# Fewer idle TensorE products around the first token chunks of an expert stage, and chunk 1 turned after expert 0's up products

## The chip, the cores and the metric

The kernel runs on one core of one Trainium2 chip. The metric is the time of one execution in microseconds (us) of device time. Names of engines: PE is TensorE, DVE is VectorE, ACT is ScalarE, POOL is GpSimd and SP is SyncE, which only issues DMAs here.

## The reference

The reference is a decoder trunk of two layers on 512 tokens of width 1024, all in float32. Each layer has a token mixer (layer 0 a sparse attention called NSA, layer 1 a latent attention called MLA) and then a mixture of 64 experts. The change lies in the mixture, which both layers have:

```python
def hier_moe(x2, w_group, b_group, w_expert, b_expert, w_gate, w_up, w_down):
    g_prob = softmax(x2 @ w_group + b_group)              # 8 groups
    grp = argmax(g_prob); g_w = g_prob[grp]
    e_logits = (x2 @ w_expert + b_expert)[grp]            # 8 experts of that group
    top_p, top_i = top_k(softmax(e_logits), 2)
    weights = g_w * top_p / sum(top_p)
    # tokens sorted by expert, padded to blocks of one expert each
    ys = (silu(xb @ w_gate[e]) * (xb @ w_up[e])) @ w_down[e]   # per block
    return sum over a token's two experts of weights * ys
```

Every token goes to two experts, so there are 1024 pairs of token and expert; each expert has a gate and an up matrix of 1024 x 256 and a down matrix of 256 x 1024.

## The kernel before

**The stages.** Four stages follow each other: NSA, the experts of layer 0, MLA, the experts of layer 1. Each engine has one instruction stream written out by hand, and semaphores tie the streams. What follows holds for each of the two expert stages, l = 0 and l = 1.

**Routing and inversion.** DVE picks each token's two experts, PE counts them (`count_tile`), and DVE computes every pair's place in the order sorted by expert. PE then inverts that order with eight small products of one-hot matrices (line 1231, "the inversion"). DVE turns the result into a list of token numbers, and POOL gathers the tokens' rows from DRAM by it in eight indirect DMAs, one for each chunk of 128 pairs (line 751, semaphores `rows_landed[0]` to `rows_landed[7]`). After that POOL issues the small loads at lines 757 and 707 to 709.

**Turning the chunks.** The products need the rows with features on the partitions. `turn_chunk(c)` on PE makes 16 transposes of a landed chunk (line 1269) and the last of them raises `chunk_turned`. ACT (line 902) and DVE (line 1973) each copy half of the chunk from PSUM to SBUF (`chunk_half`). Chunk c from 2 on also waits until chunk c - 2 was copied, as two chunks fill the four PSUM banks there are.

**An expert.** DVE takes the expert's 64 rows and multiplies them by the norm's gains (`first_block`, line 1965; tile `sb_x_block`, semaphore `block_ready`). PE makes the gate and up products (`up`, line 1173). ACT makes silu of the gate half (`gate`, line 894), DVE multiplies with the up half (`join_hidden`, line 1947), PE turns the result (`turn_hidden`, line 1248), ACT copies it (line 898), and PE makes the down products (`finish`, line 1182). Expert 0 needs chunk 0 alone; the block of expert 1 is taken when chunks 0 to 4 are copied, those of experts 2 and 3 when all eight are.

**The weights.** SP streams the experts' weights (3 MB each) through a ring of seven slots. The gate and up part of slot 0 is loaded again as soon as expert 0's up products are done; later loads wait likewise for the up or down products of earlier experts.

**Idle products.** `keep_busy(n)` makes n products of the identity with itself into a PSUM bank that nobody reads (line 1225). Each is 128 x 128 by 128 x 512 in float32, and appears in the trace as two records. There are four beside the last logits, four behind the last `count_tile`, eight behind the inversion and three behind the turn of chunk 1.

**The order of the first chunks on the other engines.** ACT: copies of chunks 0 and 1, silu of expert 0, copy of chunk 2, copy of the turned hidden rows, copies of chunks 3 and 4, silu of expert 1. DVE: copy of chunk 0, block of expert 0, copy of chunk 1, four small operations on the routing weights (`share_weights`, lines 1881 to 1884), `join_hidden` of expert 0, copies of chunks 2 to 4, block of expert 1.

Of the kernel before, what the change touches and what calls it, by code (L numbers as in the profile page):

```python
# [122 lines left out]
def build(nc, a, out, stages):  # L123
    with ExitStack() as ctx:
# [73 lines left out]
        def slot(l, u):  # L198
            return places(l, u).rearrange("p (i n) -> p i n", i=3)

        def xs_in(c):
            return xsT[:, c * P:(c + 1) * P, :].rearrange("p n k -> p (n k)")
# [954 lines left out]
        def _(pe):  # L1157
# [11 lines left out]
            def expert(weights, x_rows, bank):  # L1169

                for k in range(KD):
                    for j in range(2):
                        last = nc.tensor.matmul(  # L1173
                            ps[j * BLOCK:(j + 1) * BLOCK, bank, 0:2 * P].rearrange("p (g n) -> p g n", g=2), x_rows[:, :, k],
                            weights[:, 0:2, k * FF + j * P:k * FF + (j + 1) * P],
                            start=(k == 0), stop=(k == KD - 1))
                return last
# [45 lines left out]
            def keep_busy(n):  # L1223
                for _ in range(n):
                    nc.tensor.matmul(ps[:, 1, :].rearrange("p (i n) -> p i n", i=4), ident[:, :],
                                     ident[:, :].unsqueeze(1).to_broadcast([P, 4, P]), start=True, stop=True)

            def moe_pe(l):
# [2 lines left out]
                    last = nc.tensor.matmul(ps[:, 0, 0:CHUNKS], low_hot[:, c, :], high_hot[:, c, :],  # L1231
                                            start=(c == 0), stop=(c == TOPK * TILES - 1))
                last.then_inc(inverted, 1)
                keep_busy(8)
                base = l * EXPERTS
                def loads(u):
                    return l * len(range(u, EXPERTS, SLOTS))


                def up(n, c, turn):  # L1240
                    u = c % SLOTS
                    pe.wait_ge(block_ready, n + (base + 1))
                    pe.wait_ge(weights_loaded[u], (turn + (loads(u) + (PARTS[u] - 1) * (l + 1) + 1)) * 16)
                    expert(slot(l, u), x_block[:, c % 2], UP_BANKS[c % 2]).then_inc(up_done, 1)
# [16 lines left out]
                def turn_chunk(c):  # L1261
                    pe.wait_ge(rows_landed[c], 32 * l + 16)
                    if c >= 2:
                        pe.wait_ge(xsT_act, l * CHUNKS + c - 1)
                        pe.wait_ge(xsT_dve, l * CHUNKS + c - 1)
                    for k in range(KD):
                        for half in range(2):
                            part = slice(half * BLOCK, (half + 1) * BLOCK)
                            last = nc.tensor.transpose(
                                ps[:, CHUNK_BANK + 2 * (c % 2) + half, :].rearrange("p (n k) -> p k n", k=KD)[:, k, :],  # L1270
                                xs_in(c)[part].rearrange("p (m k) -> p k m", k=KD)[:, k, :], ident[part, part])
                    last.then_inc(chunk_turned, 1)

                turn_chunk(0)
                turn_chunk(1)
                keep_busy(3)
                up(0, 0, 0)
                turn_chunk(2)
                turn_hidden(0)
                turn_chunk(3)  # L1280
# [465 lines left out]
            for ph in range(PHASES):  # L1746
                if ph in stages:
                    if ph == 0:
                        nsa_pe()
                    if ph == 2:  # L1750
                        mla_pe()
                    if ph % 2 == 1:
                        moe_pe(ph // 2)
# [761 lines left out]
```

## Time and profile before

| | us |
|---|---|
| median of 3 runs | 1631.13 |
| lowest and highest run | 1629.96 and 1631.48 |
| the profiled execution's own time | 1633.28 |
| its span, first to last instruction | 1631.5 |
| PE busy, share of the span | 1447.4, 89% |
| mean granted TensorE clock | 0.996 of full speed |

The time of an execution is 1.8 us longer than the span of the instructions in it. PE's busy time counts idle products too, and is an average over stages with different limits.

### The profile page before, as it was taken

To read this page: it belongs to the slowest core of one execution; us is meant where nothing else is said; L and a number is where in the kernel's file an instruction comes from. 1 tells how busy PE (TensorE), PEld (TensorE's weight loads), DVE (VectorE), ACT (ScalarE), POOL (GpSimd) and SP (SyncE) were. 2 spreads that over 40 slices of the span, in tenths; PEclk is the share of its full clock that TensorE was granted. 3 is DMA by queue.
4 is the path that set the end of the run, shared out by engine and by line. 5 is a ranking of instruction groups with operands and counts; after the bars stand their busy time and mean duration, and the time that the engine had idled before them with its cause. 6 is when DMAs were issued, how large, how long until landed. Compare 5 with 4: busy or idle time off the path is not lost.

```text
span 1631.5 us, 24179 instructions
## 1 busy us (share of the span) xinstructions
PE 1447.4 (89%) x8991; PEld 903.8 (55%) x8991; DVE 605.4 (37%) x1517; ACT 341.0 (21%) x983; POOL 245.7 (15%) x290
## 2 busy tenths in 40 slices
PE   8999999999999988787878999999999977777785
PEld 3655466655566655454555555655666655555453
DVE  2145677752532221222213556423522222222225
ACT  2122377741110000000001345412100000000000
POOL 1122100000211111111112233000211111111112
PEclk9999999999999999999999999999999999999998
DMA  7115140026689999999999501473899999999997
GB/s 289 51 52 206 52 155 1 2 115 235 246 340 428 429 429 429 429 430 429 429 429 422 201 1 78 181 297 116 334 390 428 429 429 427 429 431 429 429 430 296
DMA packets 44373, 480.67 MB, mean 295 GB/s; under 512 B 11034, under 2 KB 11562, under 8 KB 24656
## 3 DMA queue, kind: packets, MB, share of 16 engines
q1 hardware_dynamic: 28144, 450.17, 65.9%
q0 software_dynamic: 15008, 25.37, 4.4%
q10 hardware_dynamic: 1152, 4.19, 0.6%
q8 instruction: 45, 0.74, 0.2%
q14 instruction: 24, 0.20, 0.0%
HBM read 461.33 MB, written 47.19 MB: 312 GB/s over the span
## 4 chain that ended last, share of the span: by engine, by line
PE 58%; DMA 32%; DVE 6%; issue 2%; ACT 1%; DVEq 0%; another core or an unknown queue 0%; POOL 0%; SPq 0%
DMA sb_arena<-moe_w 32%; PE ps L1173 12%; PE ps L1368 7%; PE ps L1583 7%; PE ps L1182 6%; PE ps L1689 2%; PE ps L1719 2%; PE ps L1704 2%; PE ps L1549 2%; PE ps L1409 2%; PE ps L1437 2%; PE ps L1433 1%; PE ps L1490 1%; PE ps L1520 1%; PE ps L1617 1%
## 5 line engine op out<-in xcount | busy, mean ns | idle before, releaser
L1173 PE MATMUL ps<-sb_arena,sb_x_block 128*64 128x256 f32 x4096 | 472.6, 383 | 91.5 <-DMA sb_arena<-moe_w 88.8
L1173 PEld LDWEIGHTS ps<-sb_arena,sb_x_block 128*64 128x64 f32 x4096 | 419.1, 197 | 198.6 <-issue 130.6
L1182 PE MATMUL ps<-sb_arena,sb_hidden_space 128*64 128x512 f32 x1024 | 247.9, 605 | 44.1 <-ACT sb_hidden_space L898 44.1
L768 POOL DMA_INDIRECT expert_rows<-sb_y_sb,sb_row_now x124 | 132.5, 1069 | 746.5 <-DVE sb_y_sb L1955 642.5
L1954 DVE COPY sb_row_now<-sb_row_of 128x1 uint32 (+1 forms) x124 | 19.1, 154 | 598.2 <-PE ps L1182 588.2
L898 ACT COPY sb_hidden_space<-ps 128x128 f32<-128x128 f32 x128 | 34.2, 267 | 755.8 <-PE ps L1248 755.8
L1182 PEld LDWEIGHTS ps<-sb_arena,sb_hidden_space 128*64 128x64 f32 x1024 | 62.1, 136 | 141.2 <-issue 73.1
L1368 PE MATMUL ps<-sb_sorted_rows,sb_arena 128*128 128x512 f32 x256 | 114.6, 594 | 2.1 <-DVE sb_arena L2199 1.3
L1965 DVE TENSOR_TENSOR sb_x_block<-sb_sorted_rows,sb_moe_gain 128x512 f32<-128x512 f32 x124 | 85.9, 693 | 25.0 <-issue 20.7
L1955 DVE COPY sb_y_sb<-ps 128x512 f32<-128x512 f32 x124 | 84.4, 681 | 0.0
L1368 PEld LDWEIGHTS ps<-sb_sorted_rows,sb_arena 128*128 128x128 f32 x256 | 46.9, 190 | 51.4 <-issue 48.8
L1123 ACT ACTIVATE sb_arena<-ps,sb_n_max_of 128x128 f32<-128x128 f32 (+3 forms) x128 | 66.6, 527 | 13.6 <-DVE sb_n_max_of L2375 13.5
L2375 DVE TENSOR_REDUCE sb_n_max_of<-ps 128x2 f32<-128x256 f32 (+1 forms) x64 | 52.6, 823 | 33.6 <-PE ps L1691 32.1
L1583 PE MATMUL ps<-sb_sorted_rows,sb_arena 128*128 128x512 f32 x128 | 57.1, 595 | 0.0
L1583 PE MATMUL ps<-sb_arena 128*128 128x512 f32 x128 | 57.0, 593 | 0.0
L1704 PE MATMUL ps<-sb_identity,sb_arena 128*128 128x128 f32 x320 | 46.2, 275 | 8.4 <-DVE sb_arena L2385 8.1
L1689 PE MATMUL ps<-sb_arena 64*128 64x128 f32 (+3 forms) x256 | 51.8, 482 | 1.3 <-ACT sb_arena L1071 0.7
L2385 DVE TENSOR_SCALAR sb_arena<-sb_arena,sb_n_weight 128x128 f32<-128x128 f32 (+3 forms) x128 | 51.4, 444 | 2.3
L1135 ACT COPY sb_arena<-ps 128x256 f32<-128x256 f32 (+1 forms) x64 | 44.4, 693 | 30.6 <-PE ps L1704 29.4
L802 POOL TENSOR_SCALAR sb_rstd<-sb_ssq 128x1 f32<-128x1 f32 x6 | 1.9, 310 | 321.1 <-ACT sb_hidden_space L846 321.1
L1719 PE MATMUL ps<-sb_arena 128*64 128x128 f32 x640 | 49.1, 283 | 0.3 <-ACT sb_arena L1135 0.3
L894 ACT ACTIVATE sb_hidden_space<-ps 128x128 f32<-128x128 f32 x128 | 35.9, 280 | 62.6 <-PE ps L1173 59.8
(308 smaller groups left out, 1506.3 us busy)
## 6 DMA issues: line engine op xcount, KB each, us to landing
sb_arena<-moe_w SPq DMA_DIRECT2D x116, 3072.0 KB, 38.2
sb_arena<-moe_w SPq DMA_DIRECT2D x10, 2048.0 KB, 7.4
sb_arena<-moe_w SPq DMA_DIRECT2D x16, 1024.0 KB, 6.0
sb_sorted_rows<-nsa_w_group SPq DMA_DIRECT2D x2, 2048.0 KB, 13.2
sb_arena<-nsa_w_group SPq DMA_DIRECT2D x2, 2048.0 KB, 7.6
sb_sorted_rows<-nsa_w_out SPq DMA_DIRECT2D x1, 4096.0 KB, 13.9
kept_rows<-sb_arena SPq DMA_DIRECT2D x8, 512.0 KB, 4.9
token_rows<-sb_arena ACTq DMA_DIRECT2D x8, 512.0 KB, 2.7
```

The source lines that it names most:

```text
L768: pool.indirect_dma_start(out=ys_dram.rearrange("r (j n) -> (r j) n", j=2), out_offset=bass.IndirectOffsetOnAxis(ap=row_now[:, u:u + 1], a ...
L1123: nc.scalar.activation(n_probs[:, s % 4, r, 0:n], ps[:, score_bank(s) + r, 0:n], ACT.Exp, bias=n_max_of[:, s % 4, r:r + 1], accum_out=n_su ...
L1173: last = nc.tensor.matmul(ps[j * BLOCK:(j + 1) * BLOCK, bank, 0:2 * P].rearrange("p (g n) -> p g n", g=2), x_rows[:, :, k], weights[:, 0:2 ...
L1182: last = nc.tensor.matmul(ps[j * BLOCK:(j + 1) * BLOCK, 2, :], hidT[:, c * BLOCK:(c + 1) * BLOCK], weights[:, 2, c * D + j * 512:c * D + ( ...
L1368: last = nc.tensor.matmul(ps[:, 4 + m % OUT_BANKS, :], hT_of[layer][:, k, t * P:(t + 1) * P], w[:, k, half * 512:(half + 1) * 512], start= ...
L1583: last = mm(ps[:, unit_bank(u), :], hT[:, k, t * P:(t + 1) * P], w[:, k, :], start=(k == 0), stop=(k == KD - 1))
L1689: mm(ps[:, bank + r, 0:n], qk_T[rows, g, c, t * P:n], qk_T[rows, g, 2 + kind, 0:n], start=True, stop=False)
L1704: last = nc.tensor.transpose(ps[:, 4 + r, j * P:(j + 1) * P], n_probs[:, s % 4, r, j * P:(j + 1) * P], ident[:, :])
L1719: last = mm(ps[r * DH:(r + 1) * DH, bank, t * P:(t + 1) * P], v_all[:, j, g, kind * DH:(kind + 1) * DH], n_probsT[:, s % 2, r, j * P:(j + ...
L1955: nc.vector.tensor_copy(y_sb[:, u, :], ps[:, 2, :]).then_inc(y_ready, 1)
L1965: return nc.vector.tensor_tensor(x_block[:, buffer].rearrange("p (a b) k -> p b a k", b=DEAL), rows.rearrange("p (b a) k -> p b a k", b=DEAL),
L2375: v.tensor_reduce(n_max_of[:, s % 4, :], ps[:, score_bank(s):score_bank(s) + 2, 0:n], AX, ALU.max, negate=True).then_inc(n_max, 1)
```

## The change

The eight idle products behind the inversion become four. The three behind the turn of chunk 1 become one, and it stands behind the turn of chunk 0. Expert 0's up products come next, and chunk 1 is turned after them.

```diff
                 last.then_inc(inverted, 1)
-                keep_busy(8)
+                keep_busy(4)
...
                 turn_chunk(0)
+                keep_busy(1)
+                up(0, 0, 0)
                 turn_chunk(1)
-                keep_busy(3)
-                up(0, 0, 0)
                 turn_chunk(2)
                 turn_hidden(0)
                 turn_chunk(3)
```

On PE the order changes at this place in each layer; this is layer 0's piece of the difference (layer 1's is the same). L1225 is an idle product, L1231 the inversion, L1269 a transpose of a chunk (16 to a chunk), L1173 expert 0's up products, L1248 `turn_hidden(0)`:

```order
 L1231 MATMUL ps<-sb_sorted_rows 128x8 x8
-L1225 MATMUL ps<-sb_identity 128x512 x8
+L1225 MATMUL ps<-sb_identity 128x512 x4
+L1269 MATMUL ps<-sb_identity,sb_sorted_rows 128x64 x16
+L1225 MATMUL ps<-sb_identity 128x512
+L1173 MATMUL ps<-sb_arena,sb_x_block 64x256 x16
 L1269 MATMUL ps<-sb_identity,sb_sorted_rows 128x64 x32
-L1225 MATMUL ps<-sb_identity 128x512 x3
-L1173 MATMUL ps<-sb_arena,sb_x_block 64x256 x16
-L1269 MATMUL ps<-sb_identity,sb_sorted_rows 128x64 x16
 L1248 MATMUL ps<-sb_identity,sb_hidden_space 128x128
```

Before, two chunks stood ahead of the up products and one between them and `turn_hidden(0)`; now it is one ahead and two between.

The streams of DVE, ACT, POOL and SP are the same as before. These are DVE's rows at that place, from the copy of chunk 0 on; L1881 to L1884 are `share_weights` and L1947 is `join_hidden` of expert 0:

```order
L1973 COPY sb_sorted_rows<-ps 128x512 [waits chunk_turned,tables_ready]
L1965 TENSOR_TENSOR sb_x_block<-sb_sorted_rows,sb_moe_gain 128x4x16x8 [waits xsT_dve,xsT_act]
L1973 COPY sb_sorted_rows<-ps 128x512 [waits chunk_turned]
L1881 TENSOR_REDUCE sb_w_work<-sb_y_sb 128x4 [waits group_exp]
L1882 SCALAR_TENSOR_TENSOR sb_w_work<-sb_w_work 128x4 [waits dve_step]
L1883 RECIPROCAL sb_wt<-sb_w_work 128x4 [waits dve_step]
L1884 TENSOR_TENSOR sb_wt<-sb_wt,sb_w_work 128x4 [waits dve_step]
L1947 TENSOR_TENSOR sb_hidden_space<-sb_hidden_space,ps 128x128 [waits silu_done,dve_step]
L1973 COPY sb_sorted_rows<-ps 128x512 [waits chunk_turned] x3
```

Nothing moved here, but the second L1973 waits for chunk 1, which PE now turns after the up products, and the rows from L1881 to L1947 stand behind it.

## Rows read from the trace of the kernel before

**Rows 1.** The page's part 4: shares of the chain that ended last.

```profile
PE 58%; DMA 32%; DVE 6%; issue 2%; ACT 1%; DVEq 0%; another core or an unknown queue 0%; POOL 0%; SPq 0%
```

**Rows 2.** Stretches: length, busy time of five engines, clock, DMA share, GB/s.

```profile
486.00:489.00 3.00, 3.00 (x28) 2.63 (x26) 1.60 (x4) 0.00 (x0) 0.76 (x1) 1.00 0.69 187
489.00:530.00 41.00, 38.51 (x281) 26.04 (x279) 10.82 (x28) 3.52 (x14) 6.75 (x7) 1.00 1.01 431
...
1200.00:1203.00 3.00, 3.00 (x30) 2.61 (x28) 1.64 (x4) 0.00 (x0) 0.42 (x1) 1.00 0.66 189
```

**Rows 3.** Timeline of PE, layer 0: start, length, line, operation, records, [idle before <-releaser].

```profile
433.44 7.11 PE L1225 MATMUL ps<-sb_identity 128*128 128x512 f32 x16
440.49 1.10 PE L1269 MATMUL ps<-sb_identity,sb_sorted_rows 64*128 64x64 f32 x16
441.93 1.10 PE L1269 MATMUL ps<-sb_identity,sb_sorted_rows 64*128 64x64 f32 x16 [0.35 <-issue]
442.96 2.84 PE L1225 MATMUL ps<-sb_identity 128*128 128x512 f32 x6
445.83 3.74 PE L1173 MATMUL ps<-sb_arena,sb_x_block 128*64 128x256 f32 x32
449.50 1.10 PE L1269 MATMUL ps<-sb_identity,sb_sorted_rows 64*128 64x64 f32 x16
450.52 0.33 PE L1248 MATMUL ps<-sb_identity,sb_hidden_space 128*128 128x128 f32 x1
...
455.38 3.74 PE L1173 MATMUL ps<-sb_arena,sb_x_block 128*64 128x256 f32 x32 [0.74 <-DVE sb_x_block L1965]
```

**Rows 4.** Timeline of ACT, layer 0.

```profile
444.22 0.59 ACT L902 COPY sb_sorted_rows<-ps 128x512 f32<-128x512 f32 x1 [8.90 <-PE ps L1269]
...
449.61 0.28 ACT L894 ACTIVATE sb_hidden_space<-ps 128x128 f32<-128x128 f32 x1 [3.27 <-PE ps L1173]
450.63 0.59 ACT L902 COPY sb_sorted_rows<-ps 128x512 f32<-128x512 f32 x1 [0.74 <-PE ps L1269]
```

**Rows 5.** Timeline of DVE, layer 0.

```profile
445.08 0.69 DVE L1965 TENSOR_TENSOR sb_x_block<-sb_sorted_rows,sb_moe_gain 128x512 f32<-128x512 f32 x1
445.76 0.69 DVE L1973 COPY sb_sorted_rows<-ps 128x512 f32<-128x512 f32 x1
...
446.99 0.16 DVE L1884 TENSOR_TENSOR sb_wt<-sb_wt,sb_w_work 128x4 f32<-128x4 f32 x1
449.99 0.29 DVE L1947 TENSOR_TENSOR sb_hidden_space<-sb_hidden_space,ps 128x128 f32<-128x128 f32 x1 [2.84 <-ACT sb_hidden_space L894]
...
452.80 0.69 DVE L1973 COPY sb_sorted_rows<-ps 128x512 f32<-128x512 f32 x1 [0.19 <-PE ps L1269]
```

**Rows 6.** Timeline of layer 1, PE and ACT at the same place.

```profile
1147.87 7.11 PE L1225 MATMUL ps<-sb_identity 128*128 128x512 f32 x16
...
1154.92 1.98 PE L1269 MATMUL ps<-sb_identity,sb_sorted_rows 64*128 64x64 f32 x32
...
1158.68 0.59 ACT L902 COPY sb_sorted_rows<-ps 128x512 f32<-128x512 f32 x1 [8.93 <-remote]
```

**Rows 7.** POOL's gathers: chunk 0, the end of all eight, issue to landing (min/median/max).

```profile
434.19 1.12 POOL L751 DMA_INDIRECT sb_sorted_rows<-token_rows,sb_token_of  x1 [10.90 <-DVE sb_token_of L1847]
...
444.07 1.10 POOL L757 DMA_DIRECT2D sb_extra_t<-sb_extra_i  x2
...
DMA to landing us min/median/max: 5.7/6.1/6.4
```

**Rows 8.** Stretches around two pauses of PE: columns as in rows 2.

```profile
901.50:903.30 1.80, 0.00 (x0) 0.00 (x0) 1.76 (x3) 1.80 (x4) 1.23 (x1) 1.00 1.03 388
1002.60:1006.03 3.43, 1.70 (x16) 1.31 (x15) 3.10 (x11) 1.44 (x7) 1.60 (x2) 1.00 0.02 5
1006.03:1009.44 3.41, 3.41 (x13) 1.93 (x12) 1.54 (x7) 1.46 (x7) 0.00 (x0) 0.50 0.00 0
```

## The prediction

> **What bounds the kernel now.** I began with the shares of the chain that ended last: PE 58%, DMA 32% [rows 1]. The DMA share is the experts' weights. The next question was where the experts' stage passes from the one to the other, and the stretches tell it: from 489 to 530 us the DMA engines move 431 GB/s at a share of 1.01, and just ahead, from 486 to 489, they move only 187 GB/s; in layer 1 the last such hole is at 1200 to 1203 with 189 GB/s [rows 2]. Up to these holes the weights' queue runs dry now and then, because a load waits for PE to free a slot; behind them it is never empty. So a shift of PE's stream ahead of the hole moves the end of the whole stage by the same amount, and a shift in one layer adds to that in the other. The change stands some 50 us ahead of the hole in both layers, so it counts in full, twice.
>
> Then I read PE, ACT and DVE around the place, in order of time. PE runs the eight idle products from 433.44, turns chunk 0 at 440.49 and chunk 1 at 441.93, runs the three idle products from 442.96 and begins expert 0's up products at 445.83 [rows 3]. PE is hardly ever idle there, but the up products don't wait for PE: they wait for DVE's block, made at 445.08 and done at 445.77 [rows 5], and that waits for the copies of chunk 0, which begin at 444.22 on ACT [rows 4]. Here is the oddity on which the change hangs. The 16 transposes of chunk 0 begin at 440.49 and take 1.10 us, yet the copy begins 3.73 us after their start. Chunk 2's transposes begin at 449.50 and its copy at 450.63, 1.13 us after [rows 3, 4]. Chunk 0's signal is thus 2.60 us later than the usual. In layer 1 it is the same: from 1154.92 to 1158.68 is 3.76 us [rows 6], 2.63 us over the usual. I call this the lateness. No row names its cause.
>
> **The change, step by step, per layer.**
>
> *Four idle products less behind the inversion.* The sixteen records take 7.11 us [rows 3], so four products are 3.56 us. They end at about 437.0, and PE is then free for chunk 0; but the rows must have landed. Chunk 0's gather is issued at 434.19 and landings take 5.7 to 6.4 us [rows 7], so it lands between 439.9 and 440.6, against the 440.49 at which it was turned before. The gain is 0 to 0.6 us; I take 0.3, near the median of 6.1 us. The rest of the 3.56 us becomes a pause of PE.
>
> *The lateness.* What it becomes no row can tell. If it comes from the products queued around the turn, it shrinks with them: eight become four ahead, eleven become five in all. If it doesn't, it stays. The bounds are 0 and 2.6 us that are left; I take half, as half of the products ahead are gone: a gain of 1.3 us.
>
> *One idle product behind chunk 0 instead of three behind chunk 1.* A product is 0.9 us (2.84 us for three [rows 3]). It runs after the transposes, while ACT and DVE copy and make the block; from the start of the copy to the end of the block are 1.55 us (444.22 to 445.77). So it costs nothing. Without that cover it would cost at most its 0.9 us.
>
> *Chunk 1 turned behind the up products.* Before, its copies and DVE's `share_weights` ran under the up products: DVE's copy from 445.76, the last small operation done at 447.15, which is 1.39 us [rows 5]. Now all that comes after the up products, and `join_hidden` of expert 0 is queued behind it on DVE. I count from the moment the up products' signal starts silu, 449.61 before [rows 4]. The first chunk turned after it is copied 1.02 us later (450.63). That is now chunk 1, so DVE's queue frees 1.39 us after that, and `join_hidden` takes 0.29 us [rows 5]; with some 0.1 us for two signals the hidden rows can be turned 2.8 us after the up products. Before it was at 450.52, 0.91 us after [rows 3]. Behind `turn_hidden` stand chunks 3 and 4; chunk 4's copy at 452.80 leads to expert 1's block, and that to its up products at 455.38, which waited for it then too (0.74 us idle) [rows 3, 5]. So everything from `turn_hidden(0)` on comes 1.9 us later, measured from expert 0's up products. On PE alone the moved transposes cost 1.0 us, which is the lower bound; PE then pauses about a microsecond for DVE. ACT holds silu of expert 0 back too, behind its copy of chunk 1, but ends before DVE. SP's first reload of slot 0 moves with expert 0's up products; it matters less, since the queue has holes behind it anyway. POOL's stream is not touched.
>
> *The clock.* From about 437 to 440 PE now pauses, and between the product and the up products it pauses again. At 1002.60 to 1006.03 PE was busy 1.70 of 3.43 us and in the next 3.41 us the granted clock was 0.50, which is the 1.2 GHz level; a pause of 1.80 us at 901.5 passed at 1.00 [rows 8]. A stretch at half clock filled with work on the path costs half of it, 1.7 us; if it falls mostly on the pauses it costs little. I take 0.4 us per layer, and keep 0 and 1.7 as bounds.
>
> Sum per layer: -0.3 - 1.3 + 0 + 1.9 + 0.4 = +0.7 us; both layers: +1.4 us. On the profiled execution that is a span of 1632.9 instead of 1631.5 and a time of 1634.7 instead of 1633.28; the profile is 2.15 us above the median, so for the median 1631.13 + 1.4 = **1632.5 us**.
>
> **A rule weighed against the trace.** The Trainium skill ("TensorE: Matmul & The Clock Gate", section "Why this matters for your kernels") advises against pauses of PE between bursts of products, because the array falls back to half rate. By it the change takes away just what kept the rate up, and the clock term would be 1.7 us in each layer, the sum +4.0 us. The rows say both: one pause passed without harm, one stretch didn't.
>
> **The rivals.**
>
> *The lateness stays.* It could be a fixed time, or belong to something that the change doesn't touch: POOL's gathers end at 444.07, just before the copy at 444.22 [rows 4, 7]. For it speaks that it is the same in both layers to 0.03 us; against it that every other chunk is copied at once. If it stays whole, the terms are -0.3 + 1.9 + 0.4 per layer, in both +4.0 us: 1635.1 us. If the signal is even tied to the gathers' end, the 0.3 is gone too: +4.6, 1635.7 us. This is slower. It decides once more than 2.2 of the 2.6 us are left, for then the sum passes 3.26 us (0.2%).
>
> *The clock falls in both layers* and expert 0's up products run at half rate. For it speaks the pause of 3 us, longer than the one that passed; against it the product still there and the transposes. With the lateness halved: 2 x (-0.3 - 1.3 + 1.9 + 1.7) = +4.0 us, 1635.1 us.
>
> *The lateness vanishes* and the clock holds: 2 x (-0.3 - 2.6 + 1.9) = -2.0 us, 1629.1 us. For it speaks that no chunk turned without eight idle products ahead of it is late at all. With the earliest landing (0.6 us) it is -2.6 us. So a gain over 3.26 us needs the moved chunk to cost less than I worked out as well, nearer to its 1.0 us.
>
> **How the numbers follow.** A measurement of this kernel can tell about 0.2%, 3.26 us, from no change. Chances: the forecast with a lateness between the ends 0.50; the lateness stays 0.22; the clock falls 0.18; the lateness vanishes 0.10. Slower by over 0.2%: 0.18 of the second, 0.13 of the third and 0.03 of the first, 0.34 together. Faster by over 0.2%: 0.04, half of the last case's good end. The rest, 0.62, is within 0.2%. The range runs from the vanished lateness, 1629.0, to the two slower cases with something of each, 1636.5; about 1 in 10 is left out above and less below.
>
> **What would show it.** In the profile after, per layer: PE pauses for about 3 us between the four products and chunk 0's transposes, which start 6.4 to 7.1 us after the first product. The time from those to ACT's copy, 3.73 us before, tells the lateness: near 2.4 is my forecast, 1.1 the vanished one, 3.7 the one that stays. From expert 0's silu to `turn_hidden` should be 2.8 us, with PE waiting for DVE's line 1947. The granted clock between 437 and 450 should be 1.00; 0.50 over the up products is the clock rival. The hole in the weights' stream should still be there before the queue fills. I am wrong if expert 1's up products move by another amount than the end of the stage does, or if DVE's small operations find another place to hide.

## The result and the profile after

The changed kernel takes 1637.51 us, median of 6 runs (1634.06 to 1639.59), against 1631.35 us (1629.96 to 1634.22) before: a ratio of 1.0037, with a 95% interval of 1.0027 to 1.0047. It's slower by 6.2 us, and the prediction (1632.5 us, at most 1636.5) was wrong. The profiled execution took 1639.59 us, its span is 1637.8 us, 6.3 us longer than before. It is the longest of the six, as the profiled execution before lies 1.9 us above its median, and its mean granted clock is 0.989 where the other five have 0.991 to 0.994.

PE in layer 0, after (columns as in [rows 3], to which these lines answer):

```profile
433.00 3.68 PE L1225 MATMUL ps<-sb_identity 128*128 128x512 f32 x8
439.27 1.15 PE L1269 MATMUL ps<-sb_identity,sb_sorted_rows 64*128 64x64 f32 x16 [2.59 <-DMA sb_sorted_rows<-token_rows,sb_token_of]
440.35 2.07 PE L1225 MATMUL ps<-sb_identity 128*128 128x512 f32 x2
444.57 5.88 PE L1173 MATMUL ps<-sb_arena,sb_x_block 128*64 128x256 f32 x32 [2.15 <-issue]
450.39 1.98 PE L1269 MATMUL ps<-sb_identity,sb_sorted_rows 64*128 64x64 f32 x32
453.30 0.33 PE L1248 MATMUL ps<-sb_identity,sb_hidden_space 128*128 128x128 f32 x1 [0.93 <-DVE sb_hidden_space L1947]
453.56 1.98 PE L1269 MATMUL ps<-sb_identity,sb_sorted_rows 64*128 64x64 f32 x32
455.47 1.94 PE L1182 MATMUL ps<-sb_arena,sb_hidden_space 128*64 128x512 f32 x8
```

ACT's copies of chunks 0 and 1 there (compare [rows 4]):

```profile
442.96 0.59 ACT L902 COPY sb_sorted_rows<-ps 128x512 f32<-128x512 f32 x1 [8.08 <-issue]
451.53 0.59 ACT L902 COPY sb_sorted_rows<-ps 128x512 f32<-128x512 f32 x1 [7.98 <-PE ps L1269]
```

PE in layer 1 (compare [rows 6]):

```profile
1157.22 1.10 PE L1269 MATMUL ps<-sb_identity,sb_sorted_rows 64*128 64x64 f32 x16 [2.46 <-DMA sb_sorted_rows<-token_rows,sb_token_of]
...
1161.94 5.61 PE L1173 MATMUL ps<-sb_arena,sb_x_block 128*64 128x256 f32 x32 [2.37 <-DVE sb_x_block L1965]
...
1172.55 3.58 PE L1182 MATMUL ps<-sb_arena,sb_hidden_space 128*64 128x512 f32 x8
```

ACT's copy of chunk 0 in layer 1:

```profile
1160.33 0.59 ACT L902 COPY sb_sorted_rows<-ps 128x512 f32<-128x512 f32 x1 [7.37 <-remote]
```

The granted clock at these places, and the last hole of the weights' stream in layer 0 (columns as in [rows 2]):

```profile
438.84:449.08 10.24, 7.66 (x40) 4.04 (x42) 2.36 (x7) 0.59 (x1) 6.50 (x9) 0.50 0.94 360
1159.05:1165.88 6.83, 4.46 (x21) 2.25 (x22) 1.38 (x2) 0.59 (x1) 3.14 (x5) 0.50 0.99 373
1172.71:1176.12 3.41, 3.41 (x10) 0.98 (x10) 1.34 (x2) 0.54 (x1) 0.00 (x0) 0.50 0.42 180
...
489.00:492.00 3.00, 3.00 (x30) 2.82 (x28) 1.60 (x4) 0.00 (x0) 0.97 (x1) 1.00 0.83 237
```

Read the lines against the forecast's signs. The pause ahead of chunk 0 is there (2.59 us). From chunk 0's transposes to its copy are still 3.69 us in layer 0 (442.96 less 439.27) and 3.11 in layer 1: most of the lateness stayed. So PE pauses a second time, 2.15 us, before the up products, and those run at the 1.2 GHz level and take 5.88 and 5.61 us, where 3.74 were needed before. The stretches at half clock begin ahead of that second pause: at 438.84 in layer 0, within the pause ahead of chunk 0, and at 1159.05 in layer 1, 0.5 us before the idle product ends. In layer 1 the clock falls once more, over the down products (3.58 us against 1.94 in layer 0). From the up products' end to `turn_hidden(0)` it's 2.85 us, as worked out. The hole in the stream stands one stretch of 3 us later than in [rows 2], and the end of the stage moves with it.

Set against the first idle product, which begins at 433.44 and 1147.87 before and at 433.00 and 1151.08 after, the shift of expert 1's up products divides like this (us):

| step | predicted | layer 0 | layer 1 |
|---|---|---|---|
| chunk 0's turn begins | -0.3 | -0.78 | -0.91 |
| lateness of its signal | -1.3 | -0.04 | -0.65 |
| moved chunk (up products' end to `turn_hidden`) | +1.9 | +1.90 | +1.88 |
| clock: up products | +0.4 | +2.14 | +1.87 |
| clock: down products | in the above | 0 | +0.96 |
| sum | +0.7 | +3.2 | +3.15 |

The two sums make 6.4 us, and the span grew by 6.3.

### The profile page after: what moved, and what is told of

The parts are those of the page before. It is cut to its first block, busy times and chain, and to the rows that moved or that the text cites. A ratio compares the mean times of both kernels' runs of the same rounds, so it can differ in the third digit from the quotient of the medians.

```text
span 1637.8 us, 24131 instructions
## 1 busy us (share of the span) xinstructions
PE 1444.1 (88%) x8967; PEld 900.8 (55%) x8967; DVE 605.4 (37%) x1517; ACT 340.9 (21%) x983; POOL 246.3 (15%) x290
## 4 chain that ended last, share of the span: by engine, by line
PE 58%; DMA 32%; DVE 6%; issue 2%; ACT 1%; DVEq 0%; POOL 0%; another core or an unknown queue 0%; SPq 0%
DMA sb_arena<-moe_w 32%; PE ps L1173 12%; PE ps L1368 7%; PE ps L1583 7%; PE ps L1182 6%; PE ps L1689 2%; PE ps L1719 2%; PE ps L1704 2%; PE ps L1549 2%; PE ps L1409 2%; PE ps L1437 2%; PE ps L1433 1%; PE ps L1490 1%; PE ps L1520 1%; PE ps L1617 1%
## 5 line engine op out<-in xcount | busy, mean ns | idle before, releaser
L1173 PE MATMUL ps<-sb_arena,sb_x_block 128*64 128x256 f32 x4096 | 476.8, 386 | 94.9 <-DMA sb_arena<-moe_w 88.6
L1173 PEld LDWEIGHTS ps<-sb_arena,sb_x_block 128*64 128x64 f32 x4096 | 420.0, 198 | 206.8 <-issue 138.9
```

The lines of the kernel that those rows point to most:

```text
L1173: last = nc.tensor.matmul(ps[j * BLOCK:(j + 1) * BLOCK, bank, 0:2 * P].rearrange("p (g n) -> p g n", g=2), x_rows[:, :, k], weights[:, 0:2 ...
```

## The experiments

My theory after the result: the lateness is a property of POOL's gathers, not of idle products, and as long as it stays, thinner cover leaves PE pausing and its clock falls. The rivals: the products ahead of or behind chunk 0 cause the lateness; or the moved chunk costs more than I had worked out. Below, "late" is the time from chunk 0's first transpose to ACT's copy (1.1 us is usual), and times in a kernel are counted from the first idle product behind the inversion. Where a kernel adds or drops a line or two, the line numbers behind them move by as much. A kernel of several runs is compared with the kernel before as it was measured beside it (1631.45, 1631.08 or 1631.49 us).

**e1_counts**: only the first count of the change.

```diff
-                keep_busy(8)
+                keep_busy(4)
```

> The kernel before with one edit: four idle products behind the inversion instead of eight; chunk 1 still turned ahead of expert 0's up products, three idle products behind it. Pause theory (the loss of the change is the moved chunk, 1.9 us per layer, plus half clock, some 2 us per layer, less the 0.8 us by which chunk 0 is turned earlier): the pause of 2.6 us ahead of chunk 0 is here too, so the clock falls here too and expert 0's up products take 5 to 6 us instead of 3.74; per layer +2.0 - 0.8, in all +1 to +3 us. Order theory (the loss is in the moved chunk alone, the half clock happens to lie there): within 0.1% of before or up to 1.6 us faster. Products theory of the late signal of chunk 0 (it comes from the products queued ahead of it): the copy of chunk 0 begins near 2.4 us after its first transpose instead of 3.73, and the kernel is faster by 2 us and more where the clock holds.

Measured: 1631.69 us against 1631.45, ratio 1.0002 (0.9993 to 1.0011). Late by 2.76 us in layer 0 and 4.22 us in layer 1 (3.73 and 3.76 before), so four products fewer ahead don't shorten it in both layers. The pause ahead of chunk 0 did bring half clock, but over the three idle products, not over the up products:

```profile
442.11 4.44 PE L1225 MATMUL ps<-sb_identity 128*128 128x512 f32 x6
446.48 3.74 PE L1173 MATMUL ps<-sb_arena,sb_x_block 128*64 128x256 f32 x32
```

PE at 442.11 takes 4.44 us for what takes 2.84 in [rows 3]. The idle products bore the slow stretch and passed on a part: the up products start 1.1 us later than before in layer 0 and 0.5 us in layer 1, at full pace. So the pause theory, which wanted up products of 5 to 6 us and 1 to 3 us more time, missed both.

**e2_order**: only the order, with all idle products kept.

```diff
                 turn_chunk(0)
-                turn_chunk(1)
                 keep_busy(3)
                 up(0, 0, 0)
+                turn_chunk(1)
```

> The kernel before with the order alone changed: eight idle products behind the inversion, chunk 0, three idle products, expert 0's up products, then chunk 1. Pause theory: no pause ahead of chunk 0, so the granted clock stays 1.00 at least until expert 0's up products are done, which take 3.7 us; from their end to the turn of expert 0's hidden rows 2.85 us instead of 0.95; in all +3.8 us, ratio 1.0023, some 2.4 us better than the changed kernel. Order theory: the whole +6 us stands here. Signal of chunk 0: late by 2.6 us as before if neither chunk 1 nor what stands behind it causes it, less if chunk 1's turn does.

Measured: 1634.31 us, ratio 1.0021 (1.0012 to 1.0030). Late 3.60 and 3.61 us, up products 3.74 us long in both layers, from their end to `turn_hidden(0)` 2.83 us; expert 1's up products come 1.75 and 1.87 us later than before. By the rows the order alone costs per layer what the prediction said. The time rose by 2.9 us, and the 3.8 expected lie within the interval. In layer 1 the clock fell to half once, for 3.4 us behind the up products, though all idle products were kept (the down products took 2.50 us instead of 1.94). Chunk 1's turn has no part in the lateness.

**e3_none_behind**: before without the three products behind chunk 1.

```diff
-                keep_busy(3)
```

> The kernel before without the three idle products behind chunk 1. Products theory, its part on the products behind the turn: chunk 0's signal loses its 2.6 us, expert 0's up products begin 2.6 us earlier, in all -5 us. Rival (the lateness isn't from products behind): chunk 0's copy still begins 3.7 us after its first transpose and the time is that of before; PE pauses some 2.8 us ahead of the up products, and if that lets the clock fall, they take 5 to 6 us and the time is +2 to +4 us.

Measured: 1635.13 us, ratio 1.0021 (1.0012 to 1.0030). Late 3.63 and 3.62 us: the products behind don't cause it either. They were cover for the clock. Expert 0's up products on PE in layer 0, without them:

```profile
444.38 5.03 PE L1173 MATMUL ps<-sb_arena,sb_x_block 128*64 128x256 f32 x32 [3.06 <-DVE sb_x_block L1964]
```

The stretch of half clock over them (columns as in [rows 2]):

```profile
443.74:447.15 3.41, 2.77 (x14) 1.63 (x16) 1.84 (x6) 0.58 (x1) 1.69 (x4) 0.50 1.03 409
```

The up products take 5.03 us (5.42 in layer 1). By the medians the three parts of the change cost 0.2 (e1), 2.9 (e2) and 3.7 us (this one, which leaves no product where the change leaves one): 6.8 together, each known to about 1.5 us, against 6.2 for the whole. The products behind the turn, which I had costed at nothing, are as dear as the moved chunk.

**e4_gather_held**: before, with POOL holding the gathers of chunks 2 to 7 until expert 0's block is made.

```diff
                 for c in range(CHUNKS):
+                    if c == 2:
+                        pool.wait_ge(block_ready, base + 1)
                     pool.indirect_dma_start(
```

> The kernel before, but POOL issues the gathers of chunks 2 to 7 only once expert 0's block is made. Gather theory of the late signal (chunk 0 is turned while the gathers of later chunks run, every chunk that is on time is turned after them): chunk 0's copy begins 1.1 us after its first transpose and expert 0's up products begin 2.6 us earlier. Rival (a fixed time, or the products ahead): 3.7 us as before. The time itself gets longer in both, because chunk 4 lands some 8 us later than before and expert 1's block needs it: +5 to +16 us; the run is for the signal, not for the time.

Measured: 1634.46 us, ratio 1.0018 (1.0009 to 1.0027). That is 3.0 us longer, less than the 5 to 16 expected; expert 1's up products come 1.35 and 1.22 us later than before. But chunks 0 and 1 are on time. ACT's copies:

```profile
440.99 0.59 ACT L904 COPY sb_sorted_rows<-ps 128x512 f32<-128x512 f32 x1 [6.31 <-PE ps L1271]
441.91 0.59 ACT L904 COPY sb_sorted_rows<-ps 128x512 f32<-128x512 f32 x1 [0.34 <-PE ps L1271]
449.85 0.28 ACT L896 ACTIVATE sb_hidden_space<-ps 128x128 f32<-128x128 f32 x1 [7.35 <-remote]
451.39 0.58 ACT L904 COPY sb_sorted_rows<-ps 128x512 f32<-128x512 f32 x1 [1.26 <-remote]
```

Chunk 0's transposes begin at 439.85, so it's late 1.14 us, the usual. Chunk 2 (transposes from 448.24) is now the one turned under the gathers, and its copy comes 3.15 us after. The lateness went where the gathers went. Even the up products, whose recorded end is 448.31, release silu only at 449.85, 1.5 us behind; before it was 0.04 us ([rows 3, 4]).

**e5_thirteen**: thirteen idle products instead of eight, so that POOL has issued everything when chunk 0 is turned.

```diff
-                keep_busy(8)
+                keep_busy(13)
```

> The kernel before with thirteen idle products behind the inversion instead of eight, so that chunk 0 is turned about 11.6 us after the first of them: POOL has issued its last gather by then (10.6 us), but the gathers' rows are still landing (to about 16.6 us). If POOL's issuing makes the signal of the transposes late (theory 'issue'), chunk 0's copy begins 1.1 to 1.2 us after its first transpose; if the rows in flight do (rival 'data'), 2.5 us or more after. The time itself is worse by some 8 us in either case (about 4 us per layer).

Measured: 1638.45 us in one run. The turns of chunks 0 and 1 on PE:

```profile
443.93 1.98 PE L1269 MATMUL ps<-sb_identity,sb_sorted_rows 64*128 64x64 f32 x32
```

ACT's copy of chunk 0:

```profile
445.06 0.58 ACT L902 COPY sb_sorted_rows<-ps 128x512 f32<-128x512 f32 x1 [10.59 <-PE ps L1269]
```

The stretch of the turn, with the DMA share and GB/s as its last columns:

```profile
443.90:446.00 2.10, 2.10 (x34) 2.01 (x34) 0.76 (x2) 0.64 (x2) 2.03 (x4) 1.00 1.02 412
```

Late 1.13 us, with the DMA engines still moving 412 GB/s. So it's POOL's issuing of gathers; rows that land alone don't delay PE. Nor do the small plain loads, which POOL was issuing at that very time (busy 2.03 of the 2.10 us).

**e6_hold_four**: before, with a shorter hold and one product behind chunk 1.

```diff
+                    if c == 4:
+                        pool.wait_ge(chunk_turned, l * CHUNKS + 1)
                     pool.indirect_dma_start(
...
-                keep_busy(3)
+                keep_busy(1)
```

> The kernel before with POOL holding the gathers of chunks 4 to 7 until chunk 0 is turned, and one idle product behind chunk 1 instead of three. POOL stands still from about 5.6 us behind the first idle product until chunk 0's signal, while the rows of chunks 1 to 3 are still landing. Theory 'issue': chunk 0's copy 1.1 us after its first transpose, at 8.2; expert 0's up products at 10.0 instead of 12.4, expert 1's at about 19.3 instead of 21.9, 2.5 us earlier per layer: about 1626.5 us. Rival 'data': copy still about 10.7, gathers of chunks 4 to 7 later by that, expert 1's up products near 22: about 1631.5 us or slower.

Measured: 1628.04 us against 1631.08, ratio 0.9982 (0.9973 to 0.9991): faster than both kernels. Late 1.14 us in both layers, expert 0's up products at 10.18 and 10.01 instead of 12.4, expert 1's at 19.79 and 19.48 instead of 21.94 and 21.68. PE in layer 0, with no pause and the clock at 1.00:

```profile
439.93 2.14 PE L1271 MATMUL ps<-sb_identity,sb_sorted_rows 64*128 64x64 f32 x32
442.00 1.12 PE L1227 MATMUL ps<-sb_identity 128*128 128x512 f32 x2
443.06 3.74 PE L1175 MATMUL ps<-sb_arena,sb_x_block 128*64 128x256 f32 x32
```

The two shifts make 4.3 us and the time fell by 3.0, less than the 4.6 expected. In this profiled execution the lead of layer 0 is gone by the end of the stage, that of layer 1 is not: by PE's timeline `turn_hidden` of the 64th expert stands at 460.94 us in layer 0, where it was at 460.92 before, and at 458.88 in layer 1, where it was at 460.82. That the weights' stream takes the lead back is likely but not shown; in e11_hold_seven's profile both layers keep most of it (458.79 and 458.96).

**e7_queue**: e2_order, with chunk 1's copies moved behind expert 0's silu (ACT) and `join_hidden` (DVE). ACT's part:

```diff
                 chunk_half(0)
-                chunk_half(1)
                 gate(base, 0)
+                chunk_half(1)
                 chunk_half(2)
```

> The kernel e2_order (eight products, chunk 0, three products, expert 0's up products, chunk 1), with chunk 1's copies on ACT and DVE moved behind silu and join_hidden of expert 0. My step of the prediction (DVE's queue holds turn_hidden(0) back) says that turn_hidden(0) comes 2.0 us after the up products instead of 2.83, since PE's own turns of chunks 1 and 2 then bind it, and expert 1's up products 0.8 us earlier per layer: about 1632.7 us. Rival: PE and the copies of chunks 1 to 4 bind expert 1's block whatever the queue, no change from e2_order's 1634.3 us.

Measured: 1632.61 us, ratio 1.0009 (1.0000 to 1.0018): 1.5 us above the kernel before, where e2_order was 2.9 above. The two intervals overlap, so the rows carry the reading. From the up products' end to `turn_hidden(0)` it's now 1.84 us in both layers instead of 2.83. The order in the queues of DVE and ACT was worth 1.0 us per layer, somewhat more than the 0.8 the step gave; the rest is PE's own turning of two chunks. Chunk 0 was late by 3.64 us in layer 0 and 4.31 in layer 1, though nothing ahead of its copy differs from e2_order: by so much the lateness varies by itself.

**e8_after_hold**: the changed kernel with e6_hold_four's hold.

```diff
+                    if c == 4:
+                        pool.wait_ge(chunk_turned, l * CHUNKS + 1)
                     pool.indirect_dma_start(
```

> The changed kernel with POOL holding the gathers of chunks 4 to 7 until chunk 0 is turned. Theory 'issue': the lateness is gone, chunk 0's copy at about 7.4 us, the second pause of PE shrinks from 2.2 to below 1 us, expert 0's up products at about 9.0 and at full or mostly full clock, expert 1's at about 20.4 instead of 25: about 1628.5 us. Rival 'data': lateness 3 us or more, half clock over the up products as in the changed kernel, about 1637.5 us.

Measured: 1630.82 us against 1631.08, ratio 0.9997 (0.9988 to 1.0007), 2.3 us above what I expected. PE in layer 0:

```profile
438.47 1.10 PE L1271 MATMUL ps<-sb_identity,sb_sorted_rows 64*128 64x64 f32 x16 [2.64 <-DMA sb_sorted_rows<-token_rows,sb_token_of]
439.50 1.12 PE L1227 MATMUL ps<-sb_identity 128*128 128x512 f32 x2
441.22 3.74 PE L1175 MATMUL ps<-sb_arena,sb_x_block 128*64 128x256 f32 x32 [0.60 <-DVE sb_x_block L1967]
```

Late 1.14 us. The pause ahead of chunk 0 is as long as after the change (2.64 us), the second one is 0.60 us, and the up products take 3.74 us in both layers. Here the clock over them holds, and expert 1's up products come 1.4 and 1.8 us earlier than before. In layer 1 the clock falls later, over expert 0's down products:

```profile
1162.76 2.64 PE L1184 MATMUL ps<-sb_arena,sb_hidden_space 128*64 128x512 f32 x8
```

So the lateness makes most of the second pause. That without it the clock would hold is not shown. The profiled execution has a mean granted clock of 0.995; of the other eleven one has as much and ten have 0.990 to 0.994, much like the changed kernel (0.989 to 0.994), and the kernel before has 0.995 to 0.997, as has e6_hold_four with the same hold, the old order and nine idle products. Those with the lower clock are mostly the longer ones (1633.75 us at 0.991, 1626.77 at 0.995), and this is the likely reason why the time missed my 1628.5. Where the clock fell in them no profile shows.

**e9_probe** and **e10_probe_hold**: is every signal of PE late while POOL issues? The third, fifth and eighth idle product raise a semaphore, and ACT copies a column at each; the second kernel does the same in e6_hold_four.

```diff
-                keep_busy(8)
+                for n in (3, 2, 3):
+                    keep_busy(n - 1)
+                    idle().then_inc(probe, 1)
```

> The kernel before with a probe: the third, fifth and eighth idle product behind the inversion each raise a semaphore (they end 2.7, 4.5 and 7.1 us after the first begins), ACT waits for each and copies one column, and DVE waits for the third too. POOL issues gathers all the time from 0.8 to 10.6 us. Theory 'any signal': PE's semaphores as such come late while POOL issues, so ACT's probe copies begin 2 us or more after their product's end, the third at 9.5 or later on ACT and DVE alike. Rival 'transposes only': the probes begin within 0.3 us of the products' ends (2.7 to 3.0, 4.5 to 4.8, 7.1 to 7.4), and only chunk 0's transposes are late (3.6 us again).

> The same probe in e6_hold_four, where POOL stands still from about 5.7 us to chunk 0's signal. Theory 'any signal': the first two probes late (or the second, which then comes when POOL has stopped, near 5.7 to 6), the third on time at 7.1 to 7.4. Rival 'transposes only': all three within 0.3 us. Chunk 0's copy 1.1 us after its first transpose in both.

Measured: 1637.64 and 1628.32 us in one run each. ACT's three probes in layer 0 of e9_probe:

```profile
434.90 0.19 ACT L909 COPY sb_probe_out<-sb_identity 128x1 f32<-128x1 f32 x1 [0.98 <-PE ps L1229]
436.62 0.19 ACT L909 COPY sb_probe_out<-sb_identity 128x1 f32<-128x1 f32 x1 [1.53 <-PE ps L1229]
439.20 0.19 ACT L909 COPY sb_probe_out<-sb_identity 128x1 f32<-128x1 f32 x1 [2.38 <-issue]
```

The first product begins at 432.05, so the probes come 2.85, 4.57 and 7.15 us after, each within 0.2 us of its product's end, in e10_probe_hold too. Signals as such aren't late; chunk 0's copy in e9_probe is (4.47 and 5.18 us).

**e11_hold_seven**: e6_hold_four with seven products behind the inversion.

> e6_hold_four with seven idle products behind the inversion instead of eight, so that chunk 0 is turned as soon as it lands (6.0 to 6.3 us). With the lateness gone the earlier turn counts in full if PE's clock holds over the short pause: expert 0's up products at about 9.2 instead of 10.1, expert 1's at about 18.9, 0.8 us per layer earlier: 1626.5 us. Rival: chunk 0's transposes fall again among POOL's issues or the landing is not earlier, or a half-clock stretch takes the gain back: no change from 1628.0 us.

Measured: 1628.70 us against 1631.49, ratio 0.9985 (0.9976 to 0.9994). Chunk 0 is turned 0.4 and 0.7 us earlier than in e6_hold_four, but chunk 1 now waits for its rows, and the up products of expert 0 start at 9.97 and 10.21, close to e6_hold_four's 10.18 and 10.01. The rival was right: no further gain.

**e12_probe_turn**: the turn itself is probed. Ahead of chunk 0, 16 transposes of old rows (DVE's block buffer) in the same form raise the first signal; chunk 0's first and ninth transposes raise the next two, for ACT; an idle product behind chunk 0 raises the fourth, for DVE.

```diff
-                keep_busy(8)
+                keep_busy(4)
+                for k in range(KD):
+                    for half in range(2):
+                        part = slice(half * BLOCK, (half + 1) * BLOCK)
+                        last = nc.tensor.transpose(
+                            ps[:, 4 + half, :].rearrange("p (n k) -> p k n", k=KD)[:, k, :],
+                            x_block[part, :, :, :].rearrange("p u n k -> p k (u n)")[:, k, :], ident[part, part])
+                last.then_inc(probe, 1)
+                keep_busy(3)
...
+                            if c == 0 and half == 0 and k in (0, 4):
+                                last.then_inc(probe, 1)
```

> The kernel before with a probe of the transposes: behind four idle products PE makes 16 transposes of expert 0's block buffer (old data, same form as a chunk's), the last raising a semaphore, then three idle products, chunk 0, whose first and ninth transposes raise it too, and one idle product behind chunk 0 that raises it; ACT copies one column at the first three signals, DVE at the fourth. All of this lies under POOL's issues. Theory 'gathered rows' (only transposes that read what a gather has just landed are late): the first probe on time, about 1.1 us after the first old transpose (at 4.7 us), the probes in chunk 0 late by 2 us or more. Rival 'transposes as such': the first probe late as well, at 6 us or more. If PE itself is held up, the product behind chunk 0 signals after 10 us too; if only the signal of the last transpose is late, the first and ninth and the product signal at 7.2, 7.7 and 9.1 us.

Measured: 1634.92 us in one run. Chunk 0's turn and the idle product behind it, PE in layer 0:

```profile
440.56 1.10 PE L1284 MATMUL ps<-sb_identity,sb_sorted_rows 64*128 64x64 f32 x16
441.59 1.12 PE L1230 MATMUL ps<-sb_identity 128*128 128x512 f32 x2
```

DVE's probe of that product:

```profile
445.47 0.15 DVE L2005 COPY sb_probe_out<-sb_identity 128x1 f32<-128x1 f32 x1 [5.39 <-remote]
```

The idle product's records end at 442.71, but its signal came at 445.47. Chunk 0's ninth transpose had signalled at 443.90, 3.3 us after the first began (0.8 us in e14_probe_hold below), as ACT's third probe shows:

```profile
443.90 0.19 ACT L909 COPY sb_probe_out<-sb_identity 128x1 f32<-128x1 f32 x1 [2.66 <-PE ps L1230]
```

So PE itself is held up among the transposes, though the record shows them, and what follows, at full pace. The transposes of old rows, at 3.6 us, were only 0.3 us late; they ran before most rows landed, so this run couldn't tell old rows from landed ones.

**e13_probe_later** and **e14_probe_hold**: the old transposes two products later, without and with the hold.

```diff
-                keep_busy(4)
+                keep_busy(6)
...
-                keep_busy(3)
+                keep_busy(1)
```

> e12_probe_turn with the old transposes two idle products later (six products, 16 transposes of the block buffer, one product, chunk 0), at 5.3 to 6.4 us, when POOL issues and the gathered rows are already landing (in e12 they stood at 3.6 to 4.7 us, before most of the landing). Theory 'transposes as such, under issue and landing': the first probe comes 2 us or more after the usual 1.1 to 1.4 us from the first old transpose. Theory 'gathered rows': the first probe still comes 1.1 to 1.4 us after it (at about 6.7 us), and only chunk 0's transposes are held up: its ninth signals more than 2 us after its first begins, and the product behind it after 10 us.

> e13_probe_later with POOL holding the gathers of chunks 4 to 7 until chunk 0 is turned: the control without issues in the turn. Both theories: chunk 0's probes run at full pace, the first 0.1 to 0.3 us after its start, the ninth 0.6 to 0.7 us, the copy 1.1 to 1.2 us, the product behind it about 2.0 us after. 'Transposes as such': the old transposes at 5.3 us, half under POOL's fourth issue, up to 1 us late. 'Gathered rows': not late.

Measured: 1633.86 and 1633.02 us in one run each. The old transposes on PE in e13_probe_later:

```profile
437.57 1.10 PE L1245 MATMUL ps<-sb_identity,sb_x_block 64*128 64x64 f32 x16
```

ACT's first probe there, which waits for the last of them:

```profile
441.45 0.19 ACT L909 COPY sb_probe_out<-sb_identity 128x1 f32<-128x1 f32 x1 [7.33 <-PE ps L1284]
```

The same transposes in e14_probe_hold:

```profile
438.00 1.10 PE L1247 MATMUL ps<-sb_identity,sb_x_block 64*128 64x64 f32 x16
```

And ACT's first probe there:

```profile
439.13 0.19 ACT L911 COPY sb_probe_out<-sb_identity 128x1 f32<-128x1 f32 x1 [4.59 <-PE ps L1247]
```

Old rows are late too: 3.88 us (3.94 in layer 1) under POOL's issues, 1.13 us with the hold. My theory of the gathered rows fell. It's the transposes as such, while POOL issues gathers and rows land.

## Why the prediction was wrong

**The bound** was read rightly for a delay: it counts in full and in each layer, 6.4 us of shift made 6.3 us of span. For a lead the times gave less than the profiled shift: 4.3 us made 3.0 (1.5 to 4.4) in e6_hold_four, 3.2 made 0.3 (a gain of 2.0 to a loss of 1.1) in e8_after_hold. For e6 the reason isn't settled; for e8 a lower clock in most executions is the likely one.

**The landing** was undersized: 0.3 us taken, 0.78 and 0.91 measured, beyond the bound of 0.6. In layer 0 chunk 0's gather was issued at 433.76 and PE began at 439.27, so it landed within 5.5 us, below the least of [rows 7], 5.7 us.

**The lateness was the first step that failed.** I let half of it go with half the idle products, on no row. It kept 2.56 of 2.60 us in layer 0 and about 2.0 in layer 1, and the 0.65 us less in layer 1 is no more than it varies by itself (3.60 to 4.31 us in e2 and e7). What holds it, e4 to e8 and e13 show: POOL's issuing of indirect DMAs while earlier ones land slows the transposes. With the issuing past (e5) or held (e4, e6, e8) it is gone. My argument against the rival, that every other chunk is copied at once, was a misreading. Chunk 1's transposes begin at 441.93 [rows 3], and ACT, which had been idle for 0.96 us, copies it only 3.83 us later, before the change:

```profile
445.76 0.59 ACT L902 COPY sb_sorted_rows<-ps 128x512 f32<-128x512 f32 x1 [0.96 <-remote]
```

This fits a PE that is held up, which e12 shows, and not a late signal of chunk 0 alone. The rival "the lateness stays" named POOL's gathers, because they end at 444.07, next to the copy at 444.22. But the signal isn't tied to their end: after the change the copy begins at 442.96, while POOL issues until 443.62.

**The moved chunk** was right to 0.02 us (1.90 and 1.88), and e2 and e7 show its two parts: about 1 us of queue order on DVE and ACT, the rest (0.9 us) PE's own turning.

**The product behind chunk 0 and the clock were the second step that failed.** I costed three products becoming one at nothing, because they lie beside the copies. With the signal late, PE pauses 2.2 us more there, and the products were cover: taking them all away costs 3.7 us by itself (e3). Half clock cost 2.1 us in layer 0 and 2.8 in layer 1; I had taken 0.4 and, from a single stretch of 3.41 us, a bound of 1.7, but the stretches were 10.24 us long in layer 0 and 6.83 and 3.41 in layer 1. The Trainium skill ("TensorE: Matmul & The Clock Gate", section "Why this matters for your kernels") advises against pauses of PE between bursts of products. The trace after the change agrees, with 0.50 from 438.84 on, within a pause of 2.59 us. Pause length alone doesn't settle it: 2.64 us ahead of chunk 0 passed unharmed in layer 0 of e8's profile.

**The range failed because I kept two rivals apart.** "The lateness stays" and "the clock falls" each gave 1635.1 us, and their chances stood side by side. They aren't alternatives, and both came. The lateness even makes most of the second pause (2.15 us after the change, 0.60 in e8), though that it alone makes the clock fall isn't shown. Together they are 2 x (-0.3 + 1.9 + 1.7) = +6.6 us, 1637.7 us, against 1637.5 measured. That sum could be written from the prediction's own terms, and the range ended below it. That it comes so close is partly luck: half clock cost 0.4 and 1.1 us more per layer than 1.7, and chunk 0's earlier turn (0.5 and 0.6 us more than 0.3) and layer 1's smaller lateness made up for it.

What stays open is how POOL's issuing reaches PE: the runs show when, not through what. The share of each of the two counts in the lost clock isn't settled either; each alone brought one stretch of 3.41 us in each layer (e1, e3), both together 6.83 to 10.24 us around the up products.

## What to carry to other kernels

If a signal is oddly late, find what sets it before you take away the work that hides the wait: here idle products were cover for a wait that they didn't cause. When two rivals can come true together, give the joint case its own sum and its own chance. And bursts of indirect DMAs on POOL belong away from PE's critical small products: holding half of them for some 3 us, with two idle products fewer, gave 3.0 us in 1631 (e6_hold_four).

## What the runs showed of the hardware

- Sixteen 64-row transposes that signal 1.13 us after they begin took 2.8 to 5.2 us while POOL issued gathers one behind the other and earlier ones landed (e1 and e9 the ends). Under the first issues, before most rows landed, they took 1.4 us (e12), and when landing went on at 412 GB/s without issues 1.13 us (e5). Idle 128 x 512 products kept their time to 0.2 us (e9); expert 0's up products came 1.5 us late (e4). That it takes both the issuing and the landing rests on one run each, e12 and e5.
- PE's recorded lengths don't show such a hold-up: the record says 1.10 us, the signal 3.9 (e13). The Trainium skill ("Perfetto Trace Analysis", section "Tensor Engine Instruction (MATMUL, LD_WEIGHTS)") says that the end of a TensorE instruction in the profile is estimated. The runs agree; the time at which a waiting engine starts is the better witness.
